# Sums of squares of a head's output: plain float32 products, or float32r products of a high and a low part, and where they stand

## The edit

Before, TensorE summed the squares with plain float32 products, ahead of the next key's products. Now ScalarE copies the sum in `LX` to float32r (`sq_hi`, in the place of `q_dec`), VectorE subtracts it from the sum (`sq_lo`, in the place of `LX`), and TensorE multiplies each half by both parts, with a float32r copy of `ones`. The square sums come behind the key products. The copy is put into ScalarE's `start_keys`, behind the Silu of the key; the weight's low part moves ahead of `sq_lo` on VectorE. `squared` now counts 5 steps in a head, and SyncE waits for the square sums of the head before ahead of the load of `sub_raw`. The last head keeps its own plain float32 sums.

```diff
--- before.py
+++ after.py
@@ -204,6 +204,7 @@
     SUB_INV = top[0]
     decay = at("decay", [P, TT, P])
     grow = at("grow", [P, TT, P])
+    Q_DEC_AT = top[0]
     q_dec = at("q_dec", [P, TT, P])
     kk_decay = at("kk_decay", [P, TT, P])
     intra = at("intra", [P, TT, P])
@@ -217,11 +218,14 @@
     hlog_hi = at("hlog_hi", [P, TT], F32R)
     hlog_lo = at("hlog_lo", [P, TT], F32R)
     later_r = at("later_r", [P, P], F32R)
+    ones_r = at("ones_r", [P, P], F32R)
     hk = at("hk", [P, 3, TT])
     K_NBETA, K_BG, K_V = range(3)
     k_stat = at("k_stat", [P, 4, TT])
     hconv = at("hconv", [P, QKV_TAPS, 3])
     assert top[0] <= R2
+    sq_lo = nc.alloc_sbuf_tensor_at("sq_lo", [P, T], F32R, offset=SUB_AT)
+    sq_hi = nc.alloc_sbuf_tensor_at("sq_hi", [P, T], F32R, offset=Q_DEC_AT)
     NP = NSUB * TT
     top[0] = XLOG_AT
     xlog_hi = at("xlog_hi", [P, TT, P], F32R)
@@ -881,6 +885,8 @@
                     sp.dma_start(sub_d[:, rows, :].rearrange("t p i -> p t i"), kk_decay[rows, :, rows])\
                         .then_inc(base_moved, 16)
                 sp.wait_ge(base_moved, moved(h, 128))
+                sp.sem_inc(waits_passed, 1)
+                sp.wait_ge(norm_mm, past(2 * h))
                 sp.dma_start(sub_raw[:, 0:SUB * SUB], sub_d.rearrange("t (b j) i -> (t b) (j i)", j=SUB))\
                     .then_inc(base_moved, 16)
 
@@ -1154,11 +1160,12 @@
             q_squares = kk_decay[:].rearrange("p t i -> p (t i)")
             o_squares = LX[:].rearrange("p t i -> p (t i)")
 
-            def start_keys(h):
+            def start_keys(h, square_hi=lambda h: None):
 
                 split_w_hi(act, "head", h, 0)
                 act.wait_ge(k_conv, 8 * h + 8)
                 act.activation(qk[:, 1], qk[:, 1], ACT.Silu).then_inc(silu_done, 1)
+                square_hi(h)
                 act.wait_ge(q_dec_done, past(h))
                 for n in range(2):
                     act.wait_ge(decay_mm, 2 * h + n + 1)
@@ -1268,7 +1275,11 @@
                 act.activation(q_squares, qk[:, 0], ACT.Square, scale=P * EPS ** 0.5).then_inc(squared, 1)
                 act.wait_ge(o_copied, past(TT * h + TT))
                 act.activation(o_squares, o_raw[:], ACT.Square).then_inc(squared, 1)
-                start_keys(h + 1)
+
+                def square_hi(_):
+                    act.wait_ge(squared, past(5 * h + 3))
+                    act.activation(sq_hi[:], o_squares, ACT.Copy).then_inc(squared, 1)
+                start_keys(h + 1, square_hi)
                 evac_conv("head", h, 4, 0, 0)
                 act.wait_ge(bank_free, 2 + 2 * head_tile(h, 2) + 2)
                 act.dma_start(gate_a_d[bass.ds(h * P, P), :], gate_a[:]).then_inc(head_out, 16)
@@ -1696,7 +1707,6 @@
 
             def start_keys(h):
 
-                split_w_lo(dve, "head", h, 0)
                 dve.wait_ge(decay_exp, 2 * h + 2)
                 dve.tensor_tensor(decay[:], decay[:], incl[:, None, :].to_broadcast([P, TT, P]), ALU.mult)
 
@@ -1726,8 +1736,10 @@
 
             gates_early(0)
             gates_late(0)
+            dve.tensor_copy(ones_r[:], ones[:])
             for half in range(2):
                 conv_half(0, 1, 1, qk[:, 1], half, k_conv, 0)
+            split_w_lo(dve, "head", 0, 0)
             start_keys(0)
             conv_half(0, 0, 0, qk[:, 0], 0, q_conv, 1)
             key_products(0)
@@ -1738,7 +1750,7 @@
             def last_sum(h, half):
                 cols = slice(half * HALF, (half + 1) * HALF)
                 lx, kk = LX[:].rearrange("p t i -> p (t i)"), kk_decay[:].rearrange("p t i -> p (t i)")
-                dve.wait_ge(squared, past(3 * h + half + 2))
+                dve.wait_ge(squared, past(5 * h + half + 2))
                 dve.tensor_tensor(lx[:, cols], lx[:, cols], kk[:, cols], ALU.add).then_inc(last_summed, 1)
 
             def last_o(h):
@@ -1832,9 +1844,12 @@
                     return
                 dve.wait_ge(s_ready, (TT - 1) * (h + 1))
                 conv_half(h + 1, 1, 1, qk[:, 1], 1, k_conv, head_tile(h, 3))
-                dve.wait_ge(squared, past(3 * h + 2))
+                dve.wait_ge(squared, past(5 * h + 2))
                 dve.tensor_tensor(LX[:], LX[:], kk_decay[:], ALU.add).then_inc(squared, 1)
                 gates_late(h + 1)
+                split_w_lo(dve, "head", h + 1, 0)
+                dve.wait_ge(squared, past(5 * h + 4))
+                dve.tensor_tensor(sq_lo[:], LX[:].rearrange("p t i -> p (t i)"), sq_hi[:], ALU.subtract).then_inc(squared, 1)
                 start_keys(h + 1)
                 conv_half(h + 1, 0, 0, qk[:, 0], 0, q_conv, head_tile(h, 4))
                 key_products(h + 1)
@@ -2368,10 +2383,11 @@
             def square_sums(h, bank):
 
                 pe.wait_ge(o_copied, past(TT * h + TT))
-                pe.wait_ge(squared, past(3 * h + 3))
+                pe.wait_ge(squared, past(5 * h + 5))
                 for half in range(2):
                     cols = slice(half * HALF, (half + 1) * HALF)
-                    pe.matmul(ps[:, bank + half], ones[:], o_squares[:, cols], start=True, stop=True)\
+                    pe.matmul(ps[:, bank + half], ones_r[:], sq_hi[:, cols], start=True, stop=False)
+                    pe.matmul(ps[:, bank + half], ones_r[:], sq_lo[:, cols], start=False, stop=True)\
                       .then_inc(norm_mm, 1)
 
             def key_products(h):
@@ -2528,8 +2544,8 @@
                     return
                 decay_sums(h + 1)
                 tile_half("head", h, 4, head_tile(h, 4), 0)
+                key_products(h + 1)
                 square_sums(h, 2)
-                key_products(h + 1)
                 tile_half("head", h, 4, head_tile(h, 4), 1)
 
             pe.wait_ge(mb_done, past(2 * KD))
```

## The program it belongs to

```python
o = gated_delta_rule_chunked(q, k, v, g, beta)
o = o * lax.rsqrt(jnp.mean(o * o, axis=-1, keepdims=True) + EPS) * onorm_g
o = o * jax.nn.silu(z)
y_a = o @ w_proj_a
```

## Where the time went without the edit

| | us |
|---|---|
| median of 3 runs | 2038.32 |
| lowest and highest of them | 2034.87, 2040.42 |
| the profiled execution | 2037.91 |
| its span, first to last instruction | 2036.2 |
| TensorE busy in the span | 1983.3 |
| VectorE busy | 1353.8 |
| ScalarE busy | 941.6 |

### One profiled run, no edit

The page is one execution under the profiler, slowest core; times in us unless marked ns, Lnnn a source line. Parts: engine busy times, 40 slices in busy tenths (PEclk is TensorE's granted clock), DMA queues, the critical chain, the costliest instruction groups (busy, mean ns, idle before and its releaser), DMA issues.

```text
span 2036.2 us, 28914 instructions
## 1 busy us (share of the span) xinstructions
PE 1983.3 (97%) x10044; PEld 1657.2 (81%) x10044; DVE 1353.8 (66%) x1985; ACT 941.6 (46%) x1284; POOL 168.0 (8%) x113
## 2 busy tenths in 40 slices
PE   6999999999999999999999999998999999999996
PEld 5788888888888888888888888887788888888883
DVE  6545454111757658576585735567999999999996
ACT  5211111111443525435254344213888887888863
POOL 0000000000000000000000000001122222222210
PEclk7999999999999999999999999997999999999998
DMA  8242423222212112121121459536999999999966
GB/s 316 58 125 73 144 72 115 63 72 78 65 53 80 54 46 70 52 80 54 46 70 42 148 195 301 178 119 238 365 373 385 385 387 379 385 381 383 399 262 255
DMA packets 211209, 373.97 MB, mean 184 GB/s; under 512 B 43237, under 2 KB 155734, under 8 KB 185686
## 3 DMA queue, kind: packets, MB, share of 16 engines
q1 hardware_dynamic: 192342, 322.09, 45.5%
q10 hardware_dynamic: 9600, 34.40, 4.4%
q0 software_dynamic: 9216, 16.80, 2.2%
HBM read 341.16 MB, written 48.85 MB: 192 GB/s over the span
## 4 chain that ended last, share of the span: by engine, by line
PE 89%; DVE 4%; ACT 3%; DMA 2%; issue 2%; SPq 0%; ACTq 0%; DVEq 0%; POOLq 0%
PE ps L690 43%; PE ps L2681 17%; PE ps L2725 9%; PE ps L2576 4%; PE ps L2431 1%; PE ps L2667 1%; PE ps L2467 1%; PE ps L2479 1%; PE ps L2439 1%; PE ps L2509 1%; PE ps L2523 1%; PE ps L2387 1%; PE ps L2412 1%; PE ps L2705 1%; PE ps L2512 1%
## 5 line engine op out<-in xcount | busy, mean ns | idle before, releaser
L585 DVE TENSOR_TENSOR mw_lo<-mw_raw,mw_hi 128x2048 fp32r<-128x2048 f32 x192 | 436.8, 2289 | 43.2 <-ACT mw_hi L580 43.0
L690 PE MATMUL ps<-h_hi,w_lo 128*128 128x512 f32 x1152 | 462.6, 402 | 0.5 <-DVE h_lo L1488 0.5
L690 PE MATMUL ps<-h_hi,w_hi 128*128 128x512 f32 x1152 | 449.4, 390 | 0.0
L690 PE MATMUL ps<-h_lo,w_hi 128*128 128x512 f32 x1152 | 448.7, 390 | 0.0
L580 ACT ACTIVATE mw_hi<-mw_raw 128x2048 fp32r<-128x2048 f32 x192 | 368.1, 1919 | 115.4 <-PE ps L2681 66.2
L690 PEld LDWEIGHTS ps<-h_hi,w_hi 128*128 128x128 f32 x1152 | 216.3, 188 | 45.9
L690 PEld LDWEIGHTS ps<-h_hi,w_lo 128*128 128x128 f32 x1152 | 216.9, 188 | 40.6 <-DVE h_lo L1488 0.6
L690 PEld LDWEIGHTS ps<-h_lo,w_hi 128*128 128x128 f32 x1152 | 216.9, 188 | 38.9
L651 DVE TENSOR_TENSOR w_lo<-w_raw,w_hi 128x1024 fp32r<-128x1024 f32 x88 | 107.6, 1223 | 151.6 <-ACT w_hi L646 148.8
L2681 PE MATMUL ps<-mw_hi,xT_lo 128*128 128x512 f32 x512 | 203.5, 397 | 3.2 <-DVE xT_lo L2107 2.4
L2681 PE MATMUL ps<-mw_hi,xT_hi 128*128 128x512 f32 x512 | 200.9, 392 | 0.0
(11 more groups left out here) (395 smaller groups left out, 3118.6 us busy)
## 6 DMA issues: line engine op xcount, KB each, us to landing
mw_raw<-in_w_dram SPq DMA_DIRECT2D x192, 1024.0 KB, 8.2
w_raw<-in_w_in_dram SPq DMA_DIRECT2D x72, 512.0 KB, 4.4
ada_b<-in_w_ada_dram SPq DMA_DIRECT2D x8, 2048.0 KB, 8.0
y_t<-y_d SPq DMA_DIRECT2D x7, 1024.0 KB, 10.2
ada_sc<-in_w_ada_dram SPq DMA_DIRECT2D x4, 1024.0 KB, 8.7
w_raw<-in_w_proj_b_dram SPq DMA_DIRECT2D x8, 512.0 KB, 4.0
merged_b_d<-sc_y ACTq DMA_DIRECT2D x8, 512.0 KB, 2.6
grow<-grow_d SPq DMA_DIRECT2D x8, 512.0 KB, 4.6
```

Of the source, the lines that this page charges most:

```text
L585: dve.tensor_tensor(mw_lo[off % NSPLIT][:], mw_raw[off % NRAW][:], mw_hi[off % NSPLIT][:], ALU.subtract).then_inc(mw_lo_done, 1)
L690: last = pe.matmul(dst, lhs[:, s, k], rhs[:, k, cols], start=(k == 0 and part == 0), stop=(k == KD - 1 and part == 2))
```

## On the chip

New time over old: 1.0064, so slower.

| | median, us | lowest to highest |
|---|---|---|
| before, run beside it | 2036.59 | 2034.60 to 2040.42 |
| after | 2049.68 | 2049.20 to 2050.17 |

The ratio is 1.0064, with a 95% interval of 1.0048 to 1.0080: the change costs 13.1 us where 8.1 was forecast. Between the two profiled executions the span grew by 2047.9 - 2036.2 = 11.7 us.

A forecast was written before the change was run, and what follows sets the result against it. TensorE, busy nearly throughout the heads, was taken as the bound. Per head a 1.96 us wait less 0.80 gained gives +1.16; seven times is +8.1 on 2037.91, so 2046.0 us, range 2041 to 2053.

The forecast's parts named there:

- The gain of the sums: Square sums on TensorE between heads: four float32r products take 0.93 us instead of 1.72, gaining 0.80 us a head.
- The new wait: Ahead of the key's transposes TensorE waits 1.96 us between starts for ScalarE's exponentials, which end 1.12 us later.
- The clock: Rival: granted clock halves behind each new wait, costing 1.5 us a head, 2056.5 us in all; chance 0.12.
- The row against it: Evidence against the clock falling: around TensorE's 0.67 us wait at 520 us the granted clock stays at 1.00.
- Unless a later wait of TensorE gives it back, and there is none: In the heads, TensorE busy 594.74 of 595.00 us: an added wait is a loss of its whole length.
- What comes later: ScalarE's logarithm, key norms, root and VectorE's output scaling come 2.7 us later, TensorE 1.16; just swallowed, 0.2 left.
- another 1.0: Further slack beyond the 0.2: TensorE wants VectorE's rows only at 645.69, the first four done at about 644.7.
- the reserve: VectorE's slack at its next meeting with TensorE: 1.78 us of idle time before 643.62.
- the late root: Root behind the square sums' logarithm, 2.7 us later; if VectorE's delay is 1.7 us more, 0.5 a head, 2049.5 us.
- The first rival: Exponentials are ready in time for the key's transposes: 2038.2 us, or 2032.3 if TensorE doesn't wait; chance 0.11.
- the third: Rival: sums save nothing, 2051.6 us, or the late root reaches TensorE, 2049.5 us; chance 0.07 for both.
- the sums' half: Float32r square sums take as long as the old ones, so a head costs 1.96 us: 2051.6 us.

The follow-up runs named there:

- norms_first: Changed kernel with the copy behind the exponentials, 6 query-tile products ahead of the key's transposes, and key norms ahead of the square sums' logarithm: 2030.99 us.
- fill_idle: Changed kernel with 8 idle 128x128 products on TensorE in each passage, ahead of the key's transposes: 2047.28 us.
- copy_twice: Changed kernel with a second ScalarE copy of the sum, into norm, right ahead of the first: 2064.75 us.
- the second: Second trace, from the changed kernel run once more with nothing changed: 2050.46 us.

## Review

### Why the prediction came out as it did

- **The time lies in the range (2041 to 2053), 3.7 us above the forecast.** Against 2036.59, the median of the runs beside it, the loss is 13.1 for 8.1. That it stays inside is in part luck: the sum has no term for the clock's falls (4.9 us in this trace) and none for the 3.1 us that came back.
- **The gain of the sums, 0.80 a head.** 0.93 us in the chain, and -0.82 a head in norms_first: it held.
- **The new wait, 1.96 us.** 2.06 measured. The copy shifted the exponentials as worked out (1.14 for 1.12, against TensorE's arrival), but the transposes start 0.14 behind their end (606.45, 606.59), not 0.06 as in the earlier trace rows. A head cost 1.28 for 1.16, 0.8 us in all.
- **The clock: here the forecast failed in size.** It was kept out of the sum as a rival with a chance of 0.12, "most of it for some heads only". It fell in 3 and in 2 of seven passages, at 1.64 us each (1.5 was estimated); fill_idle and copy_twice show that the wait brings it. The row against it, 0.67 us at 520, was a wait a third as long, and the 24 wide products ahead of the wait did not keep the clock up. The Trainium skill, in "TensorE: Matmul & The Clock Gate", section "HAM oscillation — how this bites in real kernels", tells of a loop that waits between its products and loses the clock anew in each turn. copy_twice agrees, seven falls in seven, the changed kernel in part. The waits of that loop are longer than any here; a fall behind 1.9 us is what these traces add.
- **"Unless a later wait of TensorE gives it back, and there is none".** Wrong outside the heads: in the first trace 3.1 us came back, the 2.0 us of waits for `mt_lo` and `wo_lo` among them; in the second 0.3.
- **What comes later.** The logarithm is 2.8 us later against the passage (609.96, 0.87 of it the later start; 2.7 worked out), and VectorE's idle time at the inverse shrank from 1.78 to 0.21, where 0.2 was worked out:

```profile
645.80 2.16 DVE L1801 SCALAR_TENSOR_TENSOR LX<-ps,hk,level_mask 128x128 f32<-128x128 f32 x8 [0.21 <-PE ps L2447]
```

  The "another 1.0" behind it was not there, and the reserve was read at the wrong meeting: at the inverse's first products it was 2.43 us, of which the changed kernel left 0.86 (`X` done at 643.85, products at 644.71). That the late root is swallowed was right, with less to spare than the prediction thought.
- **The first rival** (exponentials in time) fell with the seven waits; of the third, the sums' half fell with the chain, and the late root decides only where the wait is taken away.

### What to carry to other kernels

Before an instruction with a wait is moved ahead of work without one, look what that work lay over: here 1.72 us of slow sums covered exponentials that were 0.78 late, and swapping alone cost more than the faster sums gave. Put a new pass behind what the busiest engine waits for next, and cover what is left with products that are due anyway. When a wait is taken away, the next one is read from the slack of the engine that is then late, at the first place where the busiest engine needs something of it.

### What the runs showed of the hardware

The granted clock falls behind waits of 1.87 to 1.90 us ahead of narrow products in 5 of 14 passages, at 1.64 us each, and stays at 1.00 in the other nine, with waits of the same length. Behind waits of 2.8 us it falls in 7 of 7; with 1.76 us of idle products in the wait it stays up in 7 of 7. What decides between two like passages is left open.
